# Even heads: key and query activated under one table, both roots under the next, and GpSimd's first mask held behind the scaled query

## The edit

In every even head ScalarE now makes Silu and Square of the key and of the query under the Silu table, then loads the Ln/Exp table once and makes both roots and both decay exponentials there; the high part of unit 2 is written before the query's Silu. The factor 128^-0.5 of the query moves into its root: Ln takes scale 128 and bias 128 EPS, and the scaled query becomes a tensor_tensor in place of a scalar_tensor_tensor. On TensorE the sum of the query's squares moves ahead of "kk", and the unit around it is cut after 5 and 7 steps in place of 6. GpSimd's masks 1 and 2 wait for "qT" in place of "A".

```diff
-E_PE = ("rows", "l2k", "kk", "l2q", "tk", "kq", "P1", ...
+E_PE = ("rows", "l2k", "l2q", "kk", "tk", "kq", "P1", ...
-E_ACT = (..., "k_sq", "dt_lo", "dm_lo", "k_ln", "k_inv", "dm", "dt", "qs", "q_sq", "q_ln", "q_inv",
+E_ACT = (..., "k_sq", "dt_lo", "dm_lo", "qs", "q_sq", "k_ln", "k_inv", "dt", "dm", "q_ln", "q_inv",
@@ even_scalar
-            def inverse_root(name, bank, scale):
+            def inverse_root(name, bank, scale, e=0):
                 e_act.done(nc.scalar.activation(halves(std[:, :]), mx[:, bank:bank + 2, 0:HALF], ACT.Ln,
-                                                bias=eps[:, 0:1], scale=scale), name + "_ln")
+                                                bias=eps[:, e:e + 1], scale=scale), name + "_ln")
...
             e_act.done(nc.scalar.activation(sq[:, :], ks[:, :], ACT.Square), "k_sq")
-            load_table(LN_EXP)
             e_pool.wait(act, h, "df")
             e_act.done(nc.scalar.activation(dt_[:, :], dm[:, :], ACT.Relu, scale=-1.0), "dt_lo")
             e_act.wait(act, h, "dt_lo")
             e_act.done(nc.scalar.activation(dm[:, :], dm[:, :], ACT.Relu), "dm_lo")
             evacuate_conv(act, phase, i, 0, cbuf)
-            e_pe.wait(act, h, "l2k")
-            inverse_root("k", 0, 1.0)
-            e_act.wait(act, h, "dm_lo")
-            e_act.done(nc.scalar.activation(dm[:, :], dm[:, :], ACT.Exp, scale=-1.0), "dm")
             ahead(split_hi, act, phase, i, 2)
-            e_act.done(nc.scalar.activation(dt_[:, :], dt_[:, :], ACT.Exp, scale=-1.0), "dt")
-            load_table(SILU)
             e_dve.wait(act, h, "cq")
             e_act.done(nc.scalar.activation(qs[:, :], cs[:, :], ACT.Silu), "qs")
+            e_pe.wait(act, h, "l2k")
             e_act.wait(act, h, "qs")
             e_act.done(nc.scalar.activation(sq[:, :], qs[:, :], ACT.Square), "q_sq")
             load_table(LN_EXP)
+            inverse_root("k", 0, 1.0)
+            e_act.wait(act, h, "dm_lo")
+            e_act.done(nc.scalar.activation(dt_[:, :], dt_[:, :], ACT.Exp, scale=-1.0), "dt")
+            e_act.done(nc.scalar.activation(dm[:, :], dm[:, :], ACT.Exp, scale=-1.0), "dm")
             e_pe.wait(act, h, "l2q")
             e_dve.wait(act, h, "kT")
-            inverse_root("q", 2, 1.0)
+            inverse_root("q", 2, float(DN_D), 2)
@@ even_vector
-            step(nc.vector.scalar_tensor_tensor(out=qT[:, :], in0=qs[:, :], scalar=DN_D ** -0.5, in1=std[:, :],
-                                                op0=ALU.mult, op1=ALU.mult), "qT")
+            step(nc.vector.tensor_tensor(qT[:, :], qs[:, :], std[:, :], ALU.mult), "qT")
@@ even_tensor
             squares(0, "l2k")
-            U(1, 0, 6)
+            U(1, 0, 5)
+            e_act.wait(pe, h, "q_sq")
+            squares(2, "l2q")
+            U(1, 5, 7)
             e_dve.wait(pe, h, "kT")
             by_chunk(0, lambda c: at(kT, c), lambda c: at(kT, c))
             e_pe.done(mm(mx[0:TS, 1, 0:TS], kT[:, TP:T], kT[:, TP:T]), "kk")
-            e_act.wait(pe, h, "q_sq")
-            squares(2, "l2q")
-            U(1, 6, 8)
+            U(1, 7, 8)
             e_dve.wait(pe, h, "A")
@@ even_gpsimd, mask(s), for s of 1 and 2
-                    e_dve.wait(pool, h, "A")
+                    e_dve.wait(pool, h, "qT")
```

More of the change, by code:

```diff
@@ L292 @@
 A_DVE = ("zero", "gate", "sum", "ad", "relu", "softplus", "neg", "g", "gc0", "gc")
-E_PE = ("rows", "l2k", "kk", "l2q", "tk", "kq", "P1", "P2", "Q2", "P4", "Q4", "P8", "Q8", "tv", "P16", "Q16",
+E_PE = ("rows", "l2k", "l2q", "kk", "tk", "kq", "P1", "P2", "Q2", "P4", "Q4", "P8", "Q8", "tv", "P16", "Q16",
         "P32", "Q32", "P64", "Q64",
@@ L296 @@
         "os", "onorm", "Ss")
-E_ACT = ("gr", "eg", "ks", "k_sq", "dt_lo", "dm_lo", "k_ln", "k_inv", "dm", "dt", "qs", "q_sq", "q_ln", "q_inv",
+E_ACT = ("gr", "eg", "ks", "k_sq", "dt_lo", "dm_lo", "qs", "q_sq", "k_ln", "k_inv", "dt", "dm", "q_ln", "q_inv",
          "p2", "p4", "p8", "vs", "p16", "p32", "p64", "yah", "uu0", "uu1", "uu2", "us_", "uu3", "o_sq", "o_ln", "o_inv", "ybh")
@@ L336, in build @@
         cols = sb(ctx, "cols", [ROWS_1 + ROWS_2])
-        eps = sb(ctx, "eps", [2])
+        eps = sb(ctx, "eps", [3])
         dtb, nega = sb(ctx, "dtb", [DN_H]), sb(ctx, "nega", [DN_H])
@@ L2156, in _ @@
             nc.vector.memset(eps[:, 0:1], EPS)
+            nc.vector.memset(eps[:, 2:3], EPS * DN_D)
             nc.vector.memset(eps[:, 1:2], GN_EPS).then_inc(s_eps, 1)
```

## The program it belongs to

```python
def l2norm(x):
    return x * lax.rsqrt(jnp.sum(x * x, axis=-1, keepdims=True) + EPS)
...
    qkv = jax.nn.silu(qkv.astype(F32))
    q, k, v = jnp.split(qkv, 3, axis=-1)
    q = l2norm(split_heads(q, DN_HEADS)) * (DN_HEAD_DIM ** -0.5)
    k = l2norm(split_heads(k, DN_HEADS))
...
    decay = jnp.exp(jnp.where(causal, G[..., :, None] - G[..., None, :], -jnp.inf))
    a_mat = jnp.eye(c, dtype=F32) + jnp.einsum('bnhid,bnhjd->bnhij', kb, kc) * decay * strict
    aqk = jnp.einsum('bnhid,bnhjd->bnhij', qc, kc) * decay
```

## Where the time went without the edit

| what | value |
|---|---|
| median of 3 runs | 1801.2 us (1800.96 to 1802.91) |
| the profiled execution's own time | 1798.3 us |
| its span | 1796.4 us |
| TensorE matmul busy | 1734.4 us, 97% |
| VectorE busy | 1029.4 us, 57% |
| ScalarE busy | 769.7 us, 43% |
| GpSimd busy | 994.4 us, 55% |
| second head, 154.30 to 182.00 us | PE busy 24.05 of 27.70 us |
| second head, 182.00 to 250.00 us | PE busy 67.69 of 68.00 us |
| TensorE waiting for ScalarE's square of the query (L1851), four heads | 7.8 us, longest 2.2 |

### Profiler output for the unedited kernel

One profiled execution on the slowest core, in us unless ns is written; L12 is line 12 of the kernel. 1 busy time (PEld: TensorE's weight loads), 2 busy tenths in 40 slices (PEclk: granted clock), 3 DMA queues, 4 the chain that ended last, 5 costly groups with the idle time before them and its releaser, 6 DMA issues.

```text
span 1796.4 us, 33292 instructions
## 1 busy us (share of the span) xinstructions
PE 1734.4 (97%) x12839; PEld 1674.3 (93%) x12839; DVE 1029.4 (57%) x1394; ACT 769.7 (43%) x1229; POOL 994.4 (55%) x1119
## 2 busy tenths in 40 slices
PE   8999999997999999999999999999997999999998
PEld 6998989987999999999999999999996999999998
DVE  3546455555784684576364455455357774774673
ACT  4626253345553453354343243234336552452453
POOL 3544536354986686575343343343345995686663
PEclk9999999998999999999999999999999999999999
DMA  6113121321234234223341442342242233233222
GB/s 159 48 37 84 47 72 47 84 59 37 67 88 118 60 95 118 60 83 90 105 120 51 124 124 73 98 136 93 78 137 78 69 102 90 82 92 110 59 83 77
DMA packets 254342, 154.03 MB, mean 86 GB/s; under 512 B 5136, under 2 KB 246549, under 8 KB 254240
## 3 DMA queue, kind: packets, MB, share of 16 engines
q1 hardware_dynamic: 239888, 140.25, 27.2%
q10 hardware_dynamic: 14352, 12.39, 2.0%
HBM read 138.26 MB, written 14.36 MB: 85 GB/s over the span
## 4 chain that ended last, share of the span: by engine, by line
PE 47%; issue 19%; POOL 13%; DVE 11%; ACT 5%; DMA 4%; DVEq 0%; ACTq 0%; POOLq 0%; SPq 0%
PE acc L562 27%; POOL ring_lo L554 8%; PE acc L913 8%; PE mx L2221 5%; PE mx L913 4%; DVE w_sum L1198 3%; POOL ring_lo L806 3%; DMA raw<-in_ffn_w_up 2%; DMA raw<-in_ffn_w_gate 2%; DVE raw L1198 1%; POOL t_lo L1133 1%; ACT L650 1%; PE acc L585 1%; DVE ring_lo L801 1%; DVE h_raw L1273 1%
## 5 line engine op out<-in xcount | busy, mean ns | idle before, releaser
L554 POOL TENSOR_TENSOR ring_lo<-raw,ring_hi 128x256 fp32r<-128x256 f32 x372 | 292.0, 816 | 404.8 <-ACT ring_hi L546 404.8
L806 POOL TENSOR_TENSOR ring_lo<-raw,ring_hi 128x256 fp32r<-128x256 f32 (+1 forms) x432 | 395.5, 940 | 121.3 <-ACT ring_hi L793 120.5
L562 PE MATMUL acc<-xn_hi,ring_hi 128*128 128x288 f32 x1328 | 307.9, 313 | 9.3 <-DVE x L738 2.8
L562 PE MATMUL acc<-xn_hi,ring_lo 128*128 128x288 f32 x1328 | 286.2, 297 | 0.0
L562 PE MATMUL acc<-xn_lo,ring_hi 128*128 128x288 f32 x1328 | 285.4, 297 | 0.0
L793 ACT ACTIVATE ring_hi<-raw 128x512 fp32r<-128x512 f32 (+1 forms) x272 | 163.4, 612 | 207.1 <-PE acc L562 125.1
L562 PEld LDWEIGHTS acc<-xn_hi,ring_hi 128*128 128x128 f32 x1328 | 214.4, 191 | 25.0 <-issue 11.7
L562 PEld LDWEIGHTS acc<-xn_lo,ring_hi 128*128 128x128 f32 x1328 | 215.5, 190 | 0.0
L562 PEld LDWEIGHTS acc<-xn_hi,ring_lo 128*128 128x128 f32 x1328 | 215.3, 190 | 0.0
L806 POOL TENSOR_TENSOR ring_lo<-w_sum,ring_hi 128x256 fp32r<-128x256 f32 x160 | 149.9, 957 | 65.5 <-ACT ring_hi L793 65.5
L546 ACT ACTIVATE ring_hi<-raw 128x1024 fp32r<-128x1024 f32 x101 | 106.3, 1056 | 164.6 <-PE acc L562 164.1
(11 more groups left out here) (396 smaller groups left out, 3923.7 us busy)
## 6 DMA issues: line engine op xcount, KB each, us to landing
raw<-in_odd_w_in SPq DMA_DIRECT2D x48, 512.0 KB, 3.9
raw<-in_ffn_w_gate SPq DMA_DIRECT2D x44, 512.0 KB, 3.8
raw<-in_ffn_w_up SPq DMA_DIRECT2D x44, 512.0 KB, 3.8
raw<-in_ffn_w_down SPq DMA_DIRECT2D x32, 512.0 KB, 4.0
raw<-in_even_w_in SPq DMA_DIRECT2D x29, 512.0 KB, 4.1
r_s<-in_state_ret SPq DMA_DIRECT2D x8, 1024.0 KB, 5.5
raw<-in_odd_w_out SPq DMA_DIRECT2D x16, 512.0 KB, 3.8
out<-r_s ACTq DMA_DIRECT2D x8, 1024.0 KB, 4.2
```

Of the source, the lines that this page charges most:

```text
L554: ins = nc.gpsimd.tensor_tensor(w_lo[:, d, piece], raw[:, s, piece], w_hi[:, d, piece].bitcast(F32), ALU.subtract)
L562: ins = nc.tensor.matmul(out, w, mv[:, tokens], start=first and n == 0, stop=last and n == 2)
L806: ins = nc.gpsimd.tensor_tensor(ring_lo[:, r, piece], src[:, piece], ring_hi[:, r, piece].bitcast(F32), ALU.subtract)
```

## Expected

TensorE was taken to bound the even heads, so time changes by its waits: about 1.6 us a head, 6.5 us in four heads, 1801.2 - 6.5 = 1794.7 us. Predicted 1795 us, range 1791 to 1799.

## Measured

Run time went up by 1.2%.

| | changed kernel | kernel before |
|---|---|---|
| median | 1822.05 us of 4 runs (1816.94 to 1827.09) | 1801.08 us of 4 runs (1794.65 to 1802.91) |
| ratio | 1.0119, 95% interval 1.0099 to 1.0138 | |
| profiled execution: its own time, its span | 1816.94 us, 1815.1 us | 1798.3 us, 1796.4 us |
| TensorE matmul busy | 1738.4 us, 96% | 1734.4 us, 97% |
| ScalarE busy | 760.1 us | 769.7 us |

The change made the kernel slower by 1.2%. ScalarE has its eight table loads less, TensorE the same work; VectorE is "busy" for 14.7 us more, though all that the change gives it is one memset more and another form of one multiply.

What follows compares the result with a forecast made beforehand.

Steps and rivals of the forecast that it cites:

- The step that failed: GpSimd after the held masks: low part of unit 3 and mask 4 stay where they were, a few tenths of slack.
- The convolved query at 167.3 us: Second head: convolved query ready at 167.3 us; its Silu and Square end about 168.7 us, not 172.9; 1.87 us wait goes.
- The scaled key and the matrix "A" after it: Second head: scaled key at about 172.3 us, TensorE waits some 1.0 us before "kk"; "A" ends near 174.7 us.
- The scaled query itself: Plain tensor_tensor without GpSimd overlap: about 0.8 us instead of 1.82, ending near 175.6 us, not 177.6.
- The sum: kq starts about 2.0 us earlier; after P1's wait about 1.6 us a head is left, 6.5 us in four heads.
- the wait of P1 for mask 1: At the inversion's first step, P1 waits some 0.2 to 0.4 us for the held mask.
- The strongest way to the other side: Later key, held mask, low part make GpSimd last at P1 and mask 4, a microsecond more each per head: 1803 us.

## Looking back

### Why the prediction was wrong

The prediction was 1795 us, 6.5 us faster; the kernel became slower, 1822.05 against 1801.08 us.

**The main cause.** With masks 1 and 2 held until the scaled query is made, GpSimd runs both masks, the low part of weight unit 3 and the product `kbg` without a gap, just when VectorE starts the matrix inverse. VectorE's subtract of 64x64 elements with both inputs in SBUF waits for the whole rest of that run: 4.38 us in place of 0.39 to 0.59. TensorE, which needs VectorE's next subtract for the second step of the inversion (P2), is idle for 3.53 us in the second head and 14.3 us in all four, and then runs some microseconds at the lower clock level, which costs 7.2 us more in the four heads. With the hold alone, put into the kernel before, the time rose to 1816.32 us against 1796.82; with that one operand read from PSUM in the changed kernel it fell to 1796.20 us (the inverse then starts from another matrix of the same size), and with one more wait on GpSimd behind mask 2 to 1796.38 us (one run each).

**The step that failed** was "later GpSimd work (low part of unit 3, mask 4) stays where it was, with a few tenths of slack". It asked only whether GpSimd delivers in time. The low part did start late, at 184.89 us, 24.05 us into the head where before it was 22.52; and what hurt was not its lateness but that no idle time was left between it and the masks. In the kernel before GpSimd stood idle 1.75 us behind mask 2. The prediction had the same effect in its own terms, when it said that the query would be cheaper "that GpSimd no longer overlaps", and did not ask what the moved masks would overlap next.

**The convolved query at 167.3 us.** This was taken over from the kernel before, 11.1 us into the second head. It came 12.05 us into it: with the high part of unit 2 written earlier, GpSimd's low part ran beside the last two instructions of the convolution, which took 1.26 and 0.75 us in place of 0.75 and 0.28. In the first and the last head only the very last was hit (0.77 us), and the query came 0.5 us late. A wait that keeps GpSimd's low part behind the convolution brought TensorE's product of query and key (kq) forward by 1.0 us in the second head.

**The scaled key and the matrix "A" after it.** The key's root came behind the query's square, one table load and two passes, as forecast, and TensorE waited 0.75 us for the key, not 1.0. But the decay scaled by beta, which was not priced, took 1.57 us in place of 0.69, since `dt` now precedes `dm` on ScalarE and lets GpSimd mask `dt` at the same time. A wait that holds the mask of `dt` behind that scaling brought kq forward by another 0.5 us.

**The scaled query itself** was right: 0.76 us, not 1.82, where 0.8 was forecast. It was the mask's absence and not the other operation: with the hold alone in the kernel before, the old scalar_tensor_tensor took 0.76 us too.

**The sum.** The forecast was 2.0 us earlier at kq and 1.6 us earlier at the first step of the inversion (P1), in each of four heads. In the first and the last head most of this came: kq 1.7 us and P1 1.3 us earlier, with the wait of P1 for mask 1 at 0.28 and 0.21 us, as forecast (0.2 to 0.4). In the second and the third, where the convolution was hit harder, kq came 0.4 and 0.5 us earlier; the wait for mask 1, behind which P1 no longer overlaps the end of kq (1.70 us from kq to P1 in place of 1.25), took that, and P1 stayed where it was. So 2.6 us were gained up to P1 where 6.4 had been summed, and then 14.3 us of idle time and 7.2 us of slow clock followed: 18.9 us net, against 18.7 us between the spans. With three more waits on GpSimd, against all three collisions, the time was 1792.40 us against 1797.13, 4.7 us faster. So the forecast direction could be reached, once three collisions were removed that the prediction had not seen. But the kernel before was not run with the hold and these waits, and the hold alone brought its P1 forward by 0.8 and 0.6 us in two heads, so it is not shown how much of the 4.7 us the new order of ScalarE and TensorE gives.

**The strongest way to the other side** was named as GpSimd delivering late at P1 and at mask 4, at 1803 us. GpSimd was the right engine, but neither wait was the one: the wait at P1 is 0.28 us, and the large one is VectorE's, 4.38 us at its small subtract, which the prediction did not consider.

### What to carry to other kernels

When work on GpSimd is moved, look not only at who waits for its results but at which VectorE instructions will be issued beside it: those with two inputs in SBUF can pay, and for a whole run of GpSimd instructions, not for one. A semaphore wait that GpSimd doesn't need can be worth more than the time it costs, if it opens a gap there; here one such wait took the changed kernel from 1816.94 us, its fastest run, to 1796.38. The held masks left the scaled query alone (0.76 us in place of 1.82) and met a small subtract instead (4.38 us in place of 0.56), so list what the new place overlaps before counting the gain. And look at every head: the gain up to P1 was 1.3 us in two of them and nothing in the other two.

### What the runs showed of the hardware

- A VectorE tensor_tensor with both inputs in SBUF, issued during a GpSimd run, took 4.38 us (0.21 us where no GpSimd instruction ran) over the rest of mask 2, four weight parts and one product. Another took 7.69 us (alone 0.76) over nine instructions. With one input in PSUM the same place cost 0.20 us. The Trainium skill, SBUF — State Buffer, "Who interferes with whom", says that a VectorE instruction with two SBUF inputs contends with a GpSimd instruction that reads SBUF, and one with at most one such input outside the two-port modes does not: the traces agree, 4.38 against 0.20 us. By the same page's "Summary: rules for kernel authors", the second of two such instructions to issue is blocked until the first has finished; here it was blocked past the end of the first, through all that followed without a gap: 4.38 us from an instruction of which 0.2 us were left.
- It is not always so. In the kernel before, the subtract was issued at 180.40 us amid four weight parts that began at 178.77 us behind 1.75 us of idle, and was through in 0.56 us; in the changed kernel the last tap got in amid such a run too (0.75 us). In both the run had begun from idle time with the weight parts; in the long waits of the subtract masks stood ahead of them. What decides whether VectorE gets in between two GpSimd instructions, no run here shows.
- In the kernel with one more wait behind mask 2, a copy of 128x3 elements, with one SBUF input, took 3.08 us (0.37 before) while GpSimd made masks 4 and 8 and `qg` without a gap. TensorE did not wait for it.
- After 3.53 us of idle time the granted clock was 0.50 from 190.8 to 195 us with the hold alone, the 1.2 GHz level; in the two kernels that took the loss back, with waits under 0.8 us, it was 1.00 from 178 to 192 us, the same part of the head.
